# A fused decoder layer on one core: the parts of the mixing work reordered among the gathers

## The chip, the cores and the metric

The kernel runs on one core of a Trainium2 chip. The core has five engines that run their own instruction streams and meet at semaphores: TensorE (matrix products), VectorE, ScalarE, GpSimd, which issues the gathers, and SyncE, which issues the other loads. The metric is the device time of one execution in microseconds (us).

## The reference

One layer over 1024 tokens of width 1024. The mixer computes sliding-window attention (8 heads of 64, 2 key and value heads, window 128) and a chunkwise retention (4 heads of 128) from one projection of the input, gates the two branches, projects them and normalizes. The second half, PEER, picks 16 experts of 16384 for each of 8 heads and every token, gathers their rows and sums them.

```python
h = x @ w_in[l]
q_a, k_a, v_a, q_r, k_r, v_r, g_r, gate_a, gate_b = jnp.split(h, offsets, axis=-1)
...
merged = (jax.nn.sigmoid(gate_a) * (attn @ w_attn_branch[l])
          + jax.nn.sigmoid(gate_b) * (ret @ w_ret_branch[l]))
x = layer_norm(DEEPNORM_ALPHA * x + merged @ w_out[l], ln_mix_gain[l], ln_mix_bias[l])
y = peer(x, w_peer_query[l], peer_sub_keys[l], peer_down[l], peer_up[l])
x = layer_norm(DEEPNORM_ALPHA * x + y, ln_ffn_gain[l], ln_ffn_bias[l])
```

and within `peer`, for every token:

```python
half_vals, half_idx = lax.top_k(half_scores, PEER_TOPK)
top_scores, top_pos = lax.top_k(cand_scores, PEER_TOPK)
gates = jax.nn.softmax(top_scores, axis=-1).astype(x.dtype)
down = jnp.take(expert_down, eb, axis=0)
up = jnp.take(expert_up, eb, axis=0)
act = jax.nn.gelu(jnp.einsum("phkd,pd->phk", down, xb), approximate=False)
return jnp.einsum("phk,phkd->pd", gb * act, up)
```

## The kernel before, in words

The tokens are worked on in 4 blocks of 256 (two tiles of 128). A block has two kinds of work.

The gathers. A token needs 128 experts, and an expert's down and up rows lie side by side, 8 KB in all. GpSimd issues an indirect transfer (line 344) that brings one row for each of 128 pairs of token and expert, 1 MB. Two of these make a group; a block has 128 groups (`GROUPS`). The rows land in a ring of 10 buffers, that is five groups. For each group VectorE forms the dot products with the normed token (`dots`, line 1046), ScalarE applies the gelu and the gate weight and writes a diagonal (`weigh`, lines 444 to 454), and TensorE multiplies the diagonal with the up rows into an accumulator (`up`, line 666). GpSimd may write a buffer again only when `up` has read it.

The mixing. Everything that turns a block's input into its expert numbers is cut into parts (`PARTS`): the projections (`kv`, `qa`, `qr`, `kr`, `vr`, `gr`, `gate`), the attention (`scores`, `probs`, `turn`, `pv`), the retention (`ret_scores`, `ret_out`, `ret_turn`), the two branches (`branch`), the output projection (`out`), the norm and its transposition (`norm`, `x1turn`), and the ranking (`query`, `halves`, `pick`, `softmax`, `gates`, `publish`). Each engine has a generator (`mixer`) that walks through the same list and does its own share of each part. For block 0 the list runs alone, ahead of all gathers; this stretch is called the prologue. The mixing of blocks 1 to 3 is spread over groups 9 to 121 of the block before: `spread` (line 289) advances the generator until the parts done, measured by the cumulated weights `EFFORT`, keep up with the group number. The ranking of the second tile is held back and spread over the first groups of its own block (`TAIL`, at the groups in `TAIL_AT`).

What sets the order. On each engine the code order within a group is fixed: TensorE does the parts due in group g and then `up(g - 1)`; ScalarE does `weigh(g)`, then the parts due in g; VectorE does `dots(g)`, then the tail, then the parts due in g - 1. So a part that stands in group 48 on TensorE stands in 48 on ScalarE and in 49 on VectorE. The first parts (kv and the two qa) are taken earlier on TensorE. A wait in a part holds up everything behind it on that engine, the `weigh` or `up` of the gathers too.

Four banks of PSUM go round in the order of the parts (`USES`): a part on TensorE waits until its bank's former user has been read. Weights come through a ring of two buffers (`WRING`): SyncE loads pair n when the last use of pair n - 2 has ended (`LAST_USE`, line 315). Two consecutive branches share one pair, which is done with when the odd branch has run.

Lines of the helpers that the text speaks of: 520 and 525 are the projections, 538 the attention scores, 549 the turn, 559 the product with the values, 591 to 598 `ret_out`, 606 `ret_turn`, 617 the branch, 630 the output projection, 640 `x1turn`, 651 the half scores (all TensorE); 379 the exponent (ScalarE); 707 to 717 the ranking, 766 the last step of the attention scores, 776 the probabilities, 817 to 830 the norm of the retention output, 890 the last step of the norm, 983 the copies that lay out expert numbers (VectorE).

## Time and profile before

| | |
|---|---|
| median of 3 runs | 3300.92 us (3295.45 to 3305.49) |
| the profiled execution | 3298.05 us, its span 3295.9 us |
| mean granted clock of TensorE | 0.844 of full speed |
| TensorE busy | 2288.4 us, 69% of the span |
| VectorE busy | 2182.9 us, 66% |
| GpSimd busy | 1160.3 us, 35% |
| ScalarE busy | 807.9 us, 25% |
| moved by DMA | 1238.93 MB, 376 GB/s on average |

The busy shares are averages over two stretches of different kind: the prologue, in which no gathers run, and the loop, in which 1074 MB of gathered rows are moved. A wait is read as the idle time in front of an instruction, with the engine, tile and line that ended it behind the arrow.

### The profile page before, as it was taken

The page shows a single profiled execution, that of the slowest core. Times are in us where ns is not written, and L with a number is a line of the kernel's source. Part 1 is how long each engine was busy: PE and PEld are TensorE (multiplying, and loading weights), DVE is VectorE, ACT ScalarE, POOL GpSimd, SP SyncE. Part 2 cuts the span into 40 slices and gives each one's busy share as a digit, 9 for nine tenths or more (in the row PEclk, how much of TensorE's full clock was granted, in tenths as well). Part 3 has the DMA queues.
Part 4 walks back from the last instruction along what each step waited for, and adds up shares of the span by engine and source line. Part 5 has one row for each costly group of instructions (what it writes and reads, how often), then busy time and mean ns, then how long its engine had stood idle before and what let it go on. Part 6 is the DMA issues. An engine that isn't in the chain of part 4 may idle for free.

```text
span 3295.9 us, 36582 instructions
## 1 busy us (share of the span) xinstructions
PE 2288.4 (69%) x10624; PEld 1242.1 (38%) x10624; DVE 2182.9 (66%) x5201; ACT 807.9 (25%) x2952; POOL 1160.3 (35%) x1028
## 2 busy tenths in 40 slices
PE   8988457787677557787777566877867654455554
PEld 7877224554444224554534133544534200001000
DVE  2226787755578887756477878765567888756444
ACT  2001133222222224222222223322222222222222
POOL 0000333333343333434334443433343444445443
PEclk9999778999898778899978787999988777776777
DMA  4342899999999999999999999999999999999997
GB/s 167 115 153 89 343 377 380 421 421 421 404 416 408 409 378 353 419 421 421 421 398 421 401 415 354 404 421 421 418 400 421 374 422 421 417 421 408 422 421 320
DMA packets 170565, 1238.93 MB, mean 376 GB/s; under 512 B 18928, under 2 KB 19056, under 8 KB 20208
## 3 DMA queue, kind: packets, MB, share of 16 engines
q0 software_dynamic: 147456, 1073.81, 79.2%
q1 hardware_dynamic: 21744, 158.44, 12.1%
q10 hardware_dynamic: 1152, 4.19, 0.3%
q8 instruction: 90, 1.47, 0.2%
q14 instruction: 123, 1.01, 0.1%
HBM read 1232.17 MB, written 4.19 MB: 375 GB/s over the span
## 4 chain that ended last, share of the span: by engine, by line
DMA 39%; PE 24%; DVE 19%; issue 12%; ACT 4%; POOL 2%; DVEq 0%; POOLq 0%; ACTq 0%; SPq 0%
DMA rows<-rows_dram,expert 38%; PE ps L666 10%; PE ps L525 8%; DVE rows L1046 4%; POOL rows L344 2%; PE ps L520 2%; PE ps L630 2%; PE ps L617 1%; DVE rest L711 1%; DMA weights<-weights_dram 1%; DVE laid L991 1%; ACT diag L454 1%; DVE onehot L918 1%; DVE onehot L923 1%; DVE part_e L925 1%
## 5 line engine op out<-in xcount | busy, mean ns | idle before, releaser
L344 POOL DMA_INDIRECT rows<-rows_dram,expert x1024 | 1160.1, 1133 | 2101.5 <-PE ps L666 1485.8
L1046 DVE CUSTOM_DVE_ANT_0 rows<-rows,laid 128x1024 f32<-128x1024 f32 x1024 | 1226.6, 1224 | 726.6 <-DMA rows<-rows_dram,expert 697.5
L666 PE MATMUL ps<-rows,diag 128*32 128x512 f32 x4096 | 1089.7, 750 | 808.2 <-ACT diag L454 807.7
L666 PEld LDWEIGHTS ps<-rows,diag 128*32 128x32 f32 x4096 | 204.9, 125 | 1552.0 <-ACT diag L454 1119.1
L525 PE MATMUL ps<-xT,weights 128*128 128x256 f32 x2880 | 664.3, 390 | 29.6 <-DMA weights<-weights_dram 10.7
L525 PEld LDWEIGHTS ps<-xT,weights 128*128 128x128 f32 x2880 | 555.6, 196 | 183.1 <-issue 84.6
L444 ACT ACTIVATE hact<-hdot 128x2 f32<-128x2 f32 x512 | 103.9, 203 | 1883.0 <-DVE hdot L1046 1882.4
L454 ACT ACTIVATE diag<-const,hact 128x32 f32<-128x32 f32 x1024 | 272.8, 313 | 57.4 <-PE ps L666 41.3
L447 ACT ACTIVATE hact<-hact,gate 128x1 f32<-128x1 f32 x1024 | 245.6, 286 | 16.8
L630 PE MATMUL ps<-weights,merged 128*128 128x128 f32 x1024 | 125.6, 287 | 18.8 <-DVE merged L854 18.8
L520 PEld LDWEIGHTS ps<-weights,xT 128*128 128x128 f32 x1152 | 132.2, 194 | 15.3 <-issue 15.1
L630 PEld LDWEIGHTS ps<-weights,merged 128*128 128x128 f32 x1024 | 123.2, 203 | 31.9 <-DVE merged L854 22.5
L520 PE MATMUL ps<-weights,xT 128*128 128x128 f32 x1152 | 134.8, 278 | 0.0
L991 DVE COPY laid<-x 32x1024 f32<-32x1024 f32 x128 | 87.6, 685 | 2.2
L651 PE MATMUL ps<-keys,attnT 128*128 128x128 f32 x256 | 44.7, 328 | 57.3 <-ACT attnT L358 56.6
L1046 DVE DVE_READ_ACCUMULATOR2_ANT hdot<- 128x1 f32 x1024 | 84.2, 82 | 0.0
L651 PEld LDWEIGHTS ps<-keys,attnT 128*128 128x128 f32 x256 | 37.9, 227 | 83.5 <-ACT attnT L358 56.0
L851 DVE SCALAR_TENSOR_TENSOR pick8k<-pick8k,ps 128x512 f32<-128x512 f32 x32 | 21.9, 685 | 63.6 <-PE ps L617 63.4
L617 PE MATMUL ps<-attnT,weights 128*128 128x256 f32 x256 | 63.0, 389 | 0.9 <-ACT pick8k L415 0.9
L754 DVE SCALAR_TENSOR_TENSOR pick8k<-const,ps 128x256 f32<-128x256 f32 (+1 forms) x64 | 22.5, 401 | 57.5 <-PE ps L538 55.3
L617 PE MATMUL ps<-pick8k,weights 128*128 128x256 f32 x256 | 60.5, 379 | 0.0
L617 PEld LDWEIGHTS ps<-attnT,weights 128*128 128x128 f32 x256 | 46.6, 190 | 26.6 <-issue 18.8
(140 smaller groups left out, 1392.3 us busy)
## 6 DMA issues: line engine op xcount, KB each, us to landing
weights<-weights_dram SPq DMA_DIRECT2D x140, 1024.0 KB, 9.0
rows<-rows_dram,expert POOLq DMA_INDIRECT x1024, 16.2
xT<-xT_dram SPq DMA_DIRECT2D x4, 1024.0 KB, 7.0
x1n<-xn_dram SPq DMA_DIRECT2D x4, 1024.0 KB, 13.5
out_dram<-x ACTq DMA_DIRECT2D x8, 512.0 KB, 8.6
par<-par_dram SPq DMA_DIRECT2D x1, 2308.0 KB, 15.0
const<-const_dram SPq DMA_DIRECT2D x1, 730.0 KB, 8.1
keys<-keys_dram SPq DMA_DIRECT2D x1, 128.0 KB, 14.8
```

Of the source, the lines that this page charges most:

```text
L344: pool.indirect_dma_start(out=rows[:, buf].rearrange("p a d -> p (a d)"), out_offset=None, in_=rows_d, in_offset=bass.IndirectOffsetOnAxis ...
L444: act.activation(hact[:, g % DEPTH, :], hdot[:, g % DEPTH, :], ACT.Gelu).then_inc(gelu_done, 1)
L447: ins = act.activation(hact[:, g % DEPTH, i:i + 1], hact[:, g % DEPTH, i:i + 1], ACT.Copy, scale=gate[:, t, s0 + i:s0 + i + 1])
L454: ins = act.activation(diag[:, g % 2, i, :], fold, ACT.Copy, scale=hact[:, g % DEPTH, i:i + 1])
L520: last = pe.matmul(o, xT[:, k, t * P:t * P + P], w[:, u, k, :], start=k == 0, stop=k == KD - 1)
L525: last = pe.matmul(bank[:, u * NT:u * NT + NT], w[:, u, k, :], xT[:, k, :], start=k == 0, stop=k == KD - 1)
L617: last = pe.matmul(bank[:, side * NT:side * NT + NT], w[:, m % 2, side * 4 + k, :], src[:, k, :], start=k == 0, stop=k == 3)
L630: last = pe.matmul(o, merged[:, k, t * P:t * P + P], w[:, u, k, :], start=k == 0, stop=k == KD - 1)
L651: last = pe.matmul(bank[:, (t * 2 + half) * P:(t * 2 + half + 1) * P], queryT[:, half, t * P:t * P + P], keys[:, half, :], start=True, sto ...
L666: last = pe.matmul(acc[quadrant((s0 + i) % NQ), t, n * 512:n * 512 + 512], diag[:, g % 2, i, :], rows[:, buffer(g, i), 1, n * 512:n * 512 ...
L991: ins = dve.tensor_copy(laid[quadrant(s), c, :], x1[quadrant(c), t, :])
L1046: ins = dve.tensor_tensor_reduce(rows[:, buf, 0, :], rows[:, buf, 0, :], laid[:, first + i, :], 1.0, 0.0, ALU.mult, ALU.add, hdot[:, g % D ...
```

## The change

The list of parts is reordered. The exponent becomes a part of its own (`exp`), between `scores` and `probs`. Gates and branches alternate, one by one, where before two gates and two branches took turns. A head's query is projected one head ahead of its half scores, into one of two halves of the tile that holds the turned queries. The combination of the two half rankings becomes a part of its own (`combine`), in the tail too, which has 22 steps instead of 14 in a little more groups. ScalarE takes the parts due in group g - 1 instead of g, VectorE those of g - 2 instead of g - 1, and on VectorE the tail's step now follows the parts. The weights of the parts (`_EFFORT`) are new, so all parts move by some groups.

```diff
--- before.py
+++ after.py
@@ -54,29 +54,42 @@
 
 QUARTER = SLOTS // 4
 PARTS = (
-    [("kv",), ("qa", 0), ("qa", 1), ("scores", 0, 0), ("probs", 0, 0), ("qr", 0),
-     ("turn", 0, 0), ("scores", 0, 1), ("probs", 0, 1), ("qr", 1), ("pv", 0, 0), ("turn", 0, 1), ("scores", 1, 0),
-     ("probs", 1, 0), ("kr", 0), ("pv", 0, 1), ("turn", 1, 0), ("scores", 1, 1), ("probs", 1, 1), ("kr", 1),
-     ("pv", 1, 0), ("turn", 1, 1), ("vr", 0), ("pv", 1, 1), ("vr", 1),
-     ("gr", 0), ("ret_scores", 0), ("gr", 1), ("ret_out", 0), ("ret_scores", 1), ("gate", 0),
-     ("ret_turn", 0), ("ret_out", 1), ("gate", 1), ("ret_turn", 1)]
-    + [p for m in range(0, KD, 2)
-       for p in ([("gate", m), ("gate", m + 1)] if m else []) + [("branch", m), ("branch", m + 1)]]
-    + [("out", n) for n in range(4)] + [("norm", 0), ("norm", 1), ("x1turn", 0), ("x1turn", 1)]
-    + [p for h in range(PH) for p in [("query", h), ("halves", h)] + ([("pick", 0, h // 2)] if h % 2 else [])]
+    [("kv",), ("qa", 0), ("qa", 1), ("scores", 0, 0), ("qr", 0), ("exp", 0, 0), ("probs", 0, 0), ("qr", 1),
+     ("turn", 0, 0), ("scores", 0, 1), ("kr", 0), ("pv", 0, 0), ("exp", 0, 1), ("probs", 0, 1), ("kr", 1),
+     ("turn", 0, 1), ("scores", 1, 0), ("vr", 0), ("pv", 0, 1), ("exp", 1, 0), ("probs", 1, 0), ("vr", 1),
+     ("turn", 1, 0), ("scores", 1, 1), ("exp", 1, 1), ("pv", 1, 0), ("probs", 1, 1), ("turn", 1, 1), ("gr", 0),
+     ("pv", 1, 1), ("ret_scores", 0), ("gr", 1), ("ret_out", 0), ("ret_scores", 1), ("gate", 0),
+     ("ret_turn", 0), ("ret_out", 1), ("gate", 1), ("ret_turn", 1), ("branch", 0)]
+    + [p for m in range(1, KD) for p in ([("gate", m + 1)] if m + 1 < KD else []) + [("branch", m)]]
+    + [("out", n) for n in range(4)] + [("norm", 0), ("norm", 1), ("x1turn", 0), ("x1turn", 1), ("query", 0)]
+    + [p for h in range(PH) for p in ([("query", h + 1)] if h + 1 < PH else []) + [("halves", h), ("combine", h)]
+       + ([("pick", 0, h // 2)] if h % 2 else [])]
     + [("softmax", 0), ("gates", 0), ("publish",)]
 )
 
-TAIL = tuple([p for h in range(PH) for p in [("rank", h)] + ([("pick", 1, h // 2)] if h % 2 else [])] + [("softmax", 1), ("gates", 1)])
+TAIL = tuple([p for h in range(PH) for p in [("rank", h), ("combine", h)] + ([("pick", 1, h // 2)] if h % 2 else [])]
+             + [("softmax", 1), ("gates", 1)])
 HEAD = 5
-TAIL_AT = [HEAD + 3 * n for n in range(len(TAIL))]
+TAIL_AT = [HEAD + 9 * n // 4 for n in range(len(TAIL))]
 MIX_START = 9
 AHEAD = 3
 MIX_END = GROUPS - 7
 
-_EFFORT = dict.fromkeys(("kv", "qa", "qr", "kr", "vr", "gr", "gate", "out", "query"), 5) | dict.fromkeys(
-    ("branch", "ret_out", "norm"), 3) | dict.fromkeys(("scores", "halves", "pick"), 2)
-EFFORT = np.cumsum([_EFFORT.get(p[0], 1) for p in PARTS]).tolist()
+_EFFORT = {"kv": 6, "qa": 5, "qr": 5, "kr": 5, "vr": 5, "gr": 5, "gate": 5, "out": 5, "query": 5, "branch": 3, "ret_out": 4,
+           "ret_turn": 2, "ret_scores": 2, "scores": 2, "exp": 3, "probs": 3, "norm": 5, "halves": 3, "combine": 2, "pick": 3,
+           ("out", 0): 9, ("turn", 1, 1): 5, ("pv", 1, 1): 2, ("x1turn", 0): 7, ("query", 0): 7, ("scores", 0, 0): 5}
+EFFORT = np.cumsum([_EFFORT.get(p, _EFFORT.get(p[0], 1)) for p in PARTS]).tolist()
+
+
+
+def vector_group(part):
+
+    share = next(g for g in range(GROUPS) if EFFORT[PARTS.index(part)] * (MIX_END - MIX_START) <= EFFORT[-1] * (g - MIX_START + 1))
+    return share + 2
+
+
+
+assert TAIL_AT[TAIL.index(("rank", 3))] < vector_group(("vr", 0)) and TAIL_AT[TAIL.index(("rank", 7))] < vector_group(("gr", 0))
 
 PAIRS = [p for p in PARTS if p[0] in ("kv", "qa", "qr", "kr", "vr", "gr", "gate", "out", "query")
          or (p[0] == "branch" and p[1] % 2 == 0)]
@@ -86,7 +99,7 @@
 
 USES = []
 for _p in PARTS:
-    _n = {"scores": 2, "turn": 2, "ret_scores": 2, "ret_out": 2, "x1turn": 2, "norm": 0, "rank": 0, "pick": 0, "softmax": 0, "gates": 0, "probs": 0, "publish": 0}
+    _n = {"scores": 2, "turn": 2, "ret_scores": 2, "ret_out": 2, "x1turn": 2, "norm": 0, "rank": 0, "pick": 0, "combine": 0, "softmax": 0, "gates": 0, "exp": 0, "probs": 0, "publish": 0}
     USES += [(*_p, i) for i in range(_n.get(_p[0], 1))]
 USE_AT = {u: n for n, u in enumerate(USES)}
 
@@ -179,7 +192,7 @@
             vr[:, :, :].rearrange("p t n -> p (t n)"), swish.rearrange("p t n -> p (t n)"))]
         onehot = sb("onehot", [P, 2 * QUARTER, TOPK])
         cand = onehot[:, 0:QUARTER, :].rearrange("p s a -> p (s a)").rearrange("p (h c) -> p h c", h=2)
-        queryT = attnT[:, 0:2, :]
+        queryT = attnT[:, :, :].rearrange("p (h a) n -> p h a n", h=2)
         small = sb("small", [P, 32])
         stats = sb("stats", [P, RH, 6])
         mv = sb("mv", [P, RH, 2])
@@ -370,7 +383,7 @@
                         to = qrT if kind == "qr" else krT
                         copy(to[:, 2 * i:2 * i + 2, :].rearrange("p j n -> p (j n)"), (*part, 0), b,
                              P ** -0.5 if kind == "qr" else 1.0)
-                    elif kind == "scores":
+                    elif kind == "exp":
                         c, h = pos
                         n = c * KVH + h
                         lo = P if isinstance(b, int) and b == 0 and c == 0 else 0
@@ -430,7 +443,7 @@
                             act.wait_ge(experts_published, at(b, TILES, 0))
                         act.activation(kept_scores[h // 4][:, h % 4].rearrange("p a n -> p (a n)"), bank[:, 2 * NK:], ACT.Copy).then_inc(scores_kept, 1)
                     elif kind == "query":
-                        copy(queryT[:, :, :].rearrange("p a n -> p (a n)"), (*part, 0), b)
+                        copy(queryT[:, pos[0] % 2].rearrange("p a n -> p (a n)"), (*part, 0), b)
                     elif kind == "softmax":
                         t = pos[0]
                         act.wait_ge(gdiff_ready, at(b, TILES, t + 1))
@@ -468,7 +481,7 @@
                     if g in TAIL_AT:
                         next(tail)
                     if mix:
-                        spread(g, mix, done)
+                        spread(g - 1, mix, done)
                     if g == TGROUPS + 13:
                         store(b, 0)
 
@@ -649,7 +662,7 @@
                         for t in range(TILES):
                             for half in range(2):
                                 last = pe.matmul(bank[:, (t * 2 + half) * P:(t * 2 + half + 1) * P],
-                                                 queryT[:, half, t * P:t * P + P], keys[:, half, :],
+                                                 queryT[:, h % 2, half, t * P:t * P + P], keys[:, half, :],
                                                  start=True, stop=True)
                         last.then_inc(bank_full, 1)
                     yield
@@ -898,13 +911,15 @@
                             ins = top16(val[:, half, h, :], idx[:, half, h, :],
                                         bank[:, half * NK:(half + 1) * NK], rest[:, half, :])
                         ins.then_inc(emptied[bank_no(*part, 0)], 1)
-                        combine(h)
                     elif kind == "rank":
                         h = pos[0]
                         for half in range(2):
-                            top16(val[:, half, h, :], idx[:, half, h, :], kept_scores[h // 4][:, h % 4, half, :],
-                                  rest[:, half, :])
-                        combine(h)
+                            ins = top16(val[:, half, h, :], idx[:, half, h, :], kept_scores[h // 4][:, h % 4, half, :],
+                                        rest[:, half, :])
+                        ins.then_inc(step, 1)
+                        dve.wait_ge(step, count())
+                    elif kind == "combine":
+                        combine(pos[0])
                     elif kind == "pick":
 
                         t, q = pos
@@ -1031,7 +1046,7 @@
                 yield
 
 
-            MIX_STEPS, TAIL_STEPS, FIN_STEPS = 190, 114, 16
+            MIX_STEPS, TAIL_STEPS, FIN_STEPS = 190, 122, 16
 
             def dots(b, g):
 
@@ -1071,12 +1086,12 @@
                 for g in range(HEAD, GROUPS):
                     dots(b, g)
                     turn_over(b, g, mix is not None)
-                    if g in TAIL_AT:
-                        next(tail)
                     if g == MIX_START:
                         publish(b, 1)
                     if mix:
-                        spread(g - 1, mix, done)
+                        spread(g - 2, mix, done)
+                    if g in TAIL_AT:
+                        next(tail)
                     if g in (TGROUPS + 6, TGROUPS + 8, TGROUPS + 10):
                         next(output)
 
```

What stands on TensorE in the prologue after the second gate, of before (`weights` is the ring; `attnT` and `pick8k` are the two turned branches; line 525 is a gate, x16 one and x32 two of them, line 617 a branch):

```order
L525 MATMUL ps<-xT,weights 128x256 x16
L606 MATMUL ps<-const,ret 128x128 x4
L617 MATMUL ps<-attnT,weights 128x256 x4
L617 MATMUL ps<-pick8k,weights 128x256 x4
L617 MATMUL ps<-attnT,weights 128x256 x4
L617 MATMUL ps<-pick8k,weights 128x256 x4
L525 MATMUL ps<-xT,weights 128x256 x32
```

The same place of the changed kernel (538 is the gate, 619 the turn, 630 the branch there):

```order
L538 MATMUL ps<-xT,weights 128x256 x16
L619 MATMUL ps<-const,ret 128x128 x4
L630 MATMUL ps<-attnT,weights 128x256 x4
L630 MATMUL ps<-pick8k,weights 128x256 x4
L538 MATMUL ps<-xT,weights 128x256 x16
L630 MATMUL ps<-attnT,weights 128x256 x4
L630 MATMUL ps<-pick8k,weights 128x256 x4
L538 MATMUL ps<-xT,weights 128x256 x16
```

Two branches and two gates stood together; now each branch is followed by one gate, and the second branch of a pair directly by the gate that uses its buffer next. The loop has the same order, with `up` in between.

What stands on VectorE in the loop ahead of the statistics of the retention output, of before (line 983 with `gate` is the end of the tail, 792 and 797 the merge of the swish gate, 1046 the dots of two gathers, 817 the statistics):

```order
L983 COPY gate<-weighed 32x32 x16
L956 REGISTER_ALU
L788 REGISTER_ALU
L791 REGISTER_ALU
L792 SCALAR_TENSOR_TENSOR merged<-pick8k,ps 128x2x256
L795 REGISTER_ALU
L797 TENSOR_TENSOR merged<-merged,par 128x2x256
L1042 REGISTER_ALU
L1045 REGISTER_ALU
L1046 ISA rows,hdot<-rows,laid 128x1024
...
L817 BN_STATS stats<-ps 128x6 x4
```

The same place of the changed kernel (805 and 810 are the merge, 931 to 998 the last pick of the tail, 1061 the dots, 830 the statistics):

```order
L805 SCALAR_TENSOR_TENSOR merged<-pick8k,ps 128x2x256
L808 REGISTER_ALU
L810 TENSOR_TENSOR merged<-merged,par 128x2x256
...
L933 TENSOR_TENSOR onehot<-posf,const 128x1024
L935 REGISTER_ALU
L938 TENSOR_TENSOR onehot<-onehot,idxf 128x1024
L939 REGISTER_ALU
L940 TENSOR_REDUCE part_e<-onehot 128x64
...
L998 COPY expert<-ranked 32x32 x16
...
L830 BN_STATS stats<-ps 128x6 x4
```

The end of the tail stood there before; now its last pick does, and the end of the tail follows behind the statistics. The statistics were in group 46 on VectorE, with gate 0 in group 48 on TensorE; now both are in group 49.

What stands on TensorE at the end of the prologue, of before (525 a query, x16 one of them, 651 a head's half scores):

```order
L640 MATMUL ps<-const,x1n 128x128 x16
L525 MATMUL ps<-xT,weights 128x256 x16
L651 MATMUL ps<-keys,attnT 128x128 x4
L525 MATMUL ps<-xT,weights 128x256 x16
L651 MATMUL ps<-keys,attnT 128x128 x4
```

The same place of the changed kernel (538 a query, x32 two of them, 664 the half scores):

```order
L653 MATMUL ps<-const,x1n 128x128 x16
L538 MATMUL ps<-xT,weights 128x256 x32
L664 MATMUL ps<-keys,attnT 128x128 x4
L538 MATMUL ps<-xT,weights 128x256 x16
L664 MATMUL ps<-keys,attnT 128x128 x4
```

Two queries now stand ahead of the first half scores, where one did.

## Rows read from the trace of the kernel before

**Rows 1.** The page's slices of 82.4 us: what the DMA engines moved.

```profile
GB/s 167 115 153 89 343 377 380 421 421 421 404 416 408 409 378 353 419 421 421 421 398 421 401 415 354 404 421 421 418 400 421 374 422 421 417 421 408 422 421 320
```

**Rows 2.** Busy time by window: window, length, engines, TensorE's clock, DMA share, GB/s.

```profile
450.00:560.00 110.00, 78.23 (x343) 40.07 (x341) 85.97 (x235) 43.66 (x136) 37.05 (x35) 0.82 0.90 358
630.00:655.00 25.00, 18.38 (x104) 10.84 (x100) 19.20 (x54) 6.22 (x25) 9.18 (x10) 1.00 1.01 421
900.00:920.00 20.00, 17.77 (x97) 9.98 (x94) 14.24 (x26) 8.45 (x30) 10.54 (x8) 0.93 0.87 335
1200.00:1350.00 150.00, 106.84 (x505) 58.96 (x501) 115.79 (x313) 56.12 (x180) 47.48 (x47) 0.82 0.92 362
1975.00:2085.00 110.00, 81.19 (x348) 42.44 (x347) 86.61 (x239) 45.66 (x141) 34.96 (x35) 0.83 0.91 358
2610.00:2630.00 20.00, 13.62 (x46) 2.83 (x48) 17.84 (x42) 7.82 (x31) 8.95 (x7) 0.67 0.80 308
```

**Rows 3.** Waits summed: engine, tile, line, releaser: us in total, times, longest.

```profile
POOL rows L344 <- DVE expert L983: 346.1, 1, 346.1
ACT pick8k L379 <- DVE small L766: 90.0, 16, 11.6
PE ps L651 <- ACT attnT L358: 56.6, 26, 5.5
```

**Rows 4.** Timeline, ScalarE and TensorE in attention: start, us, instruction, idle before, releaser.

```profile
461.28 0.51 ACT L379 ACTIVATE pick8k<-pick8k,small 128x256 f32<-128x256 f32 x1 [10.88 <-DVE small L766]
466.09 3.47 PE L666 MATMUL ps<-rows,diag 128*32 128x512 f32 x8 [11.38 <-ACT diag L454]
```

**Rows 5.** Timeline, TensorE at the turn of the normed rows.

```profile
896.72 1.96 PE L640 MATMUL ps<-const,x1n 128*128 128x128 f32 x8 [9.80 <-DVE x1n L890]
```

**Rows 6.** Timeline, VectorE and TensorE around gate 0 in the loop.

```profile
632.65 0.89 DVE L817 BATCH_NORM_STATS2 stats<-ps 128x6 f32<-128x128 f32 x4
638.30 7.17 PE L525 MATMUL ps<-xT,weights 128*128 128x256 f32 x32 [2.30 <-DVE ret L830]
645.85 1.91 PE L666 MATMUL ps<-rows,diag 128*32 128x512 f32 x8
```

**Rows 7.** Timeline, TensorE and VectorE behind the last attention scores of the prologue.

```profile
67.50 7.17 PE L525 MATMUL ps<-xT,weights 128*128 128x256 f32 x32
74.61 1.93 PE L559 MATMUL ps<-pick8k,v 128*64 128x512 f32 x4
...
72.80 1.14 DVE L776 TENSOR_SCALAR pick8k<-pick8k,small 128x256 f32<-128x256 f32 x4
```

**Rows 8.** Timeline, TensorE's gates and branches in the prologue.

```profile
117.14 8.83 PE L525 MATMUL ps<-xT,weights 128*128 128x256 f32 x32 [3.59 <-DVE ret L830]
...
128.92 7.07 PE L525 MATMUL ps<-xT,weights 128*128 128x256 f32 x32
...
140.90 1.89 PE L617 MATMUL ps<-attnT,weights 128*128 128x256 f32 x8
142.63 1.89 PE L617 MATMUL ps<-pick8k,weights 128*128 128x256 f32 x8
144.36 13.98 PE L525 MATMUL ps<-xT,weights 128*128 128x256 f32 x64
```

**Rows 9.** Loads of weights, us 50 to 346, then 346 to 3200: count, KB, us to landing.

```profile
weights<-weights_dram SPq DMA_DIRECT2D x31, 1024.0 KB, 4.8
...
weights<-weights_dram SPq DMA_DIRECT2D x103, 1024.0 KB, 9.1
```

**Rows 10.** Timeline, TensorE and VectorE at the prologue's first ranking.

```profile
263.08 1.13 PE L651 MATMUL ps<-keys,attnT 128*128 128x128 f32 x8 [0.73 <-issue]
...
264.78 0.30 DVE L707 MAX8 val<-ps 128x8 f32<-128x128 f32 x1 [14.88 <-ACT vr L431]
...
273.52 0.30 DVE L707 MAX8 val<-ps 128x8 f32<-128x128 f32 x1 [1.67 <-ACT vr L431]
```

**Rows 11.** A window of the loop, and GpSimd's timeline in it.

```profile
820.00:850.00 30.00, 24.04 (x168) 18.50 (x168) 13.38 (x22) 4.87 (x20) 6.54 (x7) 0.77 1.01 413
...
841.58 0.94 POOL L344 DMA_INDIRECT rows<-rows_dram,expert  x1 [15.73 <-PE ps L666]
```

## The prediction

> **What bounds the kernel now.** I read first how the transfer rate runs over the span, then busy times by window, then the waits summed by cause, and last the timeline at the places where the rate falls. The slices [rows 1] show two parts. In the first four slices the memory system moves 89 to 167 GB/s: block 0's mixing runs alone, and the first gather waits 346.1 us for its expert numbers [rows 3]. After that most slices stand at 421 or 422 GB/s. I take 421 as the ceiling, since no slice is above 422, so only time below it can be won in the loop. The windows [rows 2] show where it is lost: attention of block 1's mixing, 110 us at 358 GB/s, is 110 x (1 - 358/421) = 16.5 us lost; the same stretch of the next two blocks gives 21.0 and 16.5, in all 54. The norm and turn of the mixed rows lose 20 x (1 - 335/421) = 4.1 in the window shown, which stands for three such: 12 in all. A block's end loses up to 20 x (1 - 308/421) = 5.4.
>
> The cause in attention: ScalarE's exponents wait for VectorE's scores, 90.0 us in 16 waits [rows 3]. Four of these are in each mixing. At 461.28 ScalarE has stood 10.88 us at the exponent [rows 4]; the weights for the next up-projection are queued behind it, TensorE waits 11.38, and rows are freed late, so the gathers run dry. At the norm, TensorE stands 9.80 us for the normed row at 896.72 [rows 5], with an up-projection behind it.
>
> **What goes.** In the new order three of a block's four exponents come two groups after VectorE's scores (ScalarE in group 20 against VectorE in 18 for the first), so the scores are done when ScalarE comes to them. The fourth is in the scores' own group and stands with the new waits below. I count all 54. The second turn of the normed rows was in the group of its norm on VectorE; now it is one group behind, the first three: -12. Together -66. The queries one head ahead take away TensorE's 56.6 us of waits for their copies [rows 3], but those windows run at full rate, so in the loop I count nothing.
>
> By row, the eight matmuls of the up-projection behind the 11.38 us wait took 3.47 us [rows 4], against 1.91 at 645.85 [rows 6]. The Trainium skill (TensorE: Matmul & The Clock Gate, HAM oscillation) says that waits on transfers put the matmuls behind them at the lower clock; by it, twelve waits gone would give back a further 12 x 1.56 = 18.7 us. The trace agrees on the slow up-projection, but its time lies inside the windows already counted, so nothing is added.
>
> **What comes in the prologue** (block 0's mixing, with no gathers to hide behind).
>
> Weights. Two buffers serve them in turn, and a pair of branches shares one tile. Before, two gates stood between two pairs of branches. Now branch and gate alternate: gate 3, 5 and 7 use the buffer of a branch pair whose last use is the branch immediately ahead of them, so their load is issued only then. A load lands 4.8 us after issue in this stretch [rows 9]: 3 x 4.8 = 14.4. Gates 4 and 6 are loaded after gate 3 and 5, with one branch as cover, 144.36 - 140.90 = 3.46 [rows 8]: 2 x 1.34 = 2.7. Together +17.1; nothing else is beside it. The bounds are 14 and 20.
>
> A 1 MB load of the Trainium skill's table (DMA: Bandwidth & Descriptors, Bandwidth) takes 6.15 us; by that the sum would be 3 x 6.15 + 2 x 2.69 = 23.8. The trace has 4.8, and that is used.
>
> Clock. The gate behind a 3.59 us idle took 8.83 us, an undisturbed one 7.07 [rows 8]. Three gates behind longer idles: 3 x 1.76 = +5.3 (0 to 8).
>
> The last turn of attention. Its scores end near 67.5, its probabilities at 72.80 + 1.14 = 73.94 [rows 7], 6.4 us later. Before, a 7.17 us matmul (half of the keys) lay in that time. Now only one 64x512 product of 1.93 does: 6.4 - 1.9 = +4.5.
>
> Queries. TensorE now runs query 1 (7.07) before the first head's half scores [rows 10], so VectorE's first ranking starts not at 264.78 but at 263.08 - 0.73 + 7.07 + 1.13 + 0.57 = 271.1, 6.4 later. From there VectorE has no idle but the 1.67 at 273.52, of which 0.6 goes: +5.8. The first gather waits for this chain's end.
>
> Prologue: 17.1 + 5.3 + 4.5 + 5.8 = +32.7, bounds 22 and 39.
>
> **What comes in the loop.**
>
> Gate 0. Its bank is the one that VectorE frees when it has scaled the first half of the retention output. Before, VectorE did that in group 46 and gate 0 stood in group 48; TensorE waited 2.30 us, at full rate [rows 2, 6]. Now both are in group 49, and one more group of ranking work (the last pick, about 8 us) stands on VectorE two groups before. From VectorE's first statistics to the start of gate 0 it is 638.30 - 632.65 = 5.7 us [rows 6], and two dots of 1.2 stand ahead: gate 0 starts no sooner than 8 us after group 49's rows land, 13 after group 48's (two gathers of 1.05 MB at 421 GB/s are 5.0 us). With the pick's 8 us not yet worked off, it is up to 4 later. Behind it are 7.17 us of gate and 1.91 of up-projection before group 48's rows are free: 22 to 26 us after landing. An exponent wait now costs 54/12 = 4.5 on average; this wait is as long as the longest of these and has a 7.17 us matmul behind it, so I take twice that, 9 per block. Bounds: 0, as the 2.30 us wait now, and 21.0, as a whole attention stretch.
>
> Other waits. Turns, scores and the last exponent now meet VectorE in the same group or one group later in four places (groups 22, 29, 36 to 38, 40). I take 4 per block, about one exponent wait; bounds 0 and 18, four of them.
>
> Weights in the loop. A load lands 9.1 us after issue [rows 9]. Two groups lie between branch 1 and gate 3, and they pass in 10 us or more when gathers set the pace, but in 2 x 1.91 when TensorE is late. Behind gate 0 it is late. I take 4 per block; bounds 0 and 15.8, three times (9.1 - 3.8).
>
> Sum: 17 per block, three blocks, +51; the bounds of all three do not come together, and I keep 3 and 28 per block. At a block's end VectorE's work is one group later, against the deepest loss of 5.4 there now: +2 per block, +6 (0 to 15).
>
> **The sum.** The profiled execution took 3298.05 us, with a span of 3295.9; it lies 2.9 under the median of 3300.92 and inside the runs' 3295.45 to 3305.49. 3298.05 - 66 + 32.7 + 51 + 6 = 3321.8. Forecast: 3322, slower by 0.6%. This measurement can tell about 0.3% (10 us) from no change.
>
> **The rivals.**
>
> Slack in the ring (faster). The ring holds rows of five groups, so an up-projection that ends late need not starve the gathers: at 841.58 GpSimd had stood 15.73 us for it, and the 30 us around lost only 30 x (1 - 413/421) = 0.6 [rows 11]. If the new waits stay inside that, they cost 3 per block: 3298 - 66 + 32.7 + 9 + 0 = 3274. It decides at gate 0, at about these 16 us of GpSimd's standing. For it: the 2.30 us wait of today, at 421 GB/s. Against it: group 47's rows are freed about when group 48's land, so by the 22 to 26 us above GpSimd would stand 20 or more. Chance 0.20.
>
> Half of the waits (no difference). The new waits cost 8 to 11 per block, as when gate 0 alone loses: 3298 - 66 + 32.7 + 30 + 3 = 3298. For it: TensorE has slack behind group 55, so the weights come in time. Chance 0.18.
>
> TensorE as the bound behind gate 0 (far slower). Gate and branch now stand in groups 49 to 72 instead of 48 to 77; a late TensorE finds each of three gates' weights late too and doesn't catch up: 30 per block, 3298 - 66 + 32.7 + 90 + 10 = 3365. Against it: 8 gates of 7.07, 8 branches of 3.46 and 24 up-projections of 1.91 are 130 us, and 24 groups of rows at 421 GB/s take 120 us before any weights. Chance 0.12.
>
> The forecast itself, with new waits of 11 to 24 per block: 0.50. That the exponents still wait, so that the 54 stay, I hold to be excluded by the distance of two groups.
>
> **How the numbers follow.** Faster by over 0.3% is the first rival, 0.20. Within 0.3% is the second, 0.18. Slower is the forecast and the third rival, 0.62. The range reaches from the first rival's 3274 nearly to the third's: 3274 to 3358. The forecast's own range, from 11 and 24 per block and the prologue's bounds, is 3300 to 3345.
>
> **What would show it.** Right: the waits of the exponents for the scores fall from 90.0 us to a few; the first gather is issued near 379 instead of 346; TensorE shows waits for weights at three gates of the prologue, near 4.8 us each, with slower matmuls behind; in each loop block the rate is 421 through attention and through the norm, and falls behind gate 0, where TensorE's wait for the scaled retention output is near 10 us. Wrong: a first gather at 360 or earlier would put the prologue's terms down; full rate in the stretch of groups 48 to 60 would show the slack of the ring, and the kernel would be faster.

## The result and the profile after

The changed kernel takes 3381.07 us (3372.08 to 3385.89, 4 runs), against 3300.78 us in the same runs: the ratio is 1.024, with an interval of 1.0225 to 1.0256. It is slower by 80 us, where 21 were forecast. The profiled execution took 3385.89 us, with a span of 3383.0; that is 87.1 over the span of before, and the two stretches share it: the first gather is issued 38.5 us later, the loop takes 48.6 us longer.

The page of the changed kernel, the slices (84.6 us each) and two shares of the chain that ended last:

```profile
span 3383.0 us, 36603 instructions
...
GB/s 175 87 125 112 200 422 415 382 355 376 414 421 413 389 410 421 370 360 359 406 417 420 390 411 420 378 375 372 401 416 421 394 384 421 421 415 413 421 422 324
...
DMA 36%; PE 33%; DVE 16%; issue 10%; POOL 2%; ACT 2%; DVEq 0%; POOLq 0%; ACTq 0%; SPq 0%
```

The dips at the norm and in attention [rows 1] are replaced by wider ones, three slices long, a little later in each block. TensorE has 33% of the chain; on the page of before it has 24%. The first window of [rows 2] in the changed kernel, and three behind it (window, length, busy time of the engines, TensorE's clock, DMA share, GB/s):

```profile
450.00:560.00 110.00, 75.79 (x308) 37.18 (x308) 86.26 (x220) 38.33 (x134) 41.94 (x36) 0.83 1.01 421
600.00:640.00 40.00, 17.96 (x85) 7.51 (x86) 30.41 (x73) 15.01 (x50) 9.70 (x11) 0.66 0.86 351
640.00:700.00 60.00, 42.20 (x268) 28.55 (x268) 48.77 (x131) 12.96 (x46) 19.43 (x18) 0.86 0.90 364
700.00:770.00 70.00, 56.09 (x256) 37.44 (x256) 40.72 (x99) 16.95 (x62) 24.49 (x21) 0.88 0.93 368
```

Attention runs at 421 now, where 358 stood. The loss is behind it. The waits of the changed kernel, summed (engine, tile, line, releaser: us, times, longest):

```profile
POOL rows L357 <- DVE expert L998: 384.7, 1, 384.7
ACT diag L467 <- PE ps L679: 289.7, 75, 11.1
PE ps L538 <- DMA weights<-weights_dram: 106.0, 22, 8.6
PE ps L538 <- DVE ret L843: 52.5, 4, 16.3
PE ps L562 <- DVE pick8k L789: 48.6, 12, 12.3
PE ps L551 <- DVE vr L796: 27.0, 3, 9.4
ACT pick8k L392 <- DVE small L779: 3.8, 1, 3.8
```

The exponents' wait fell from 90.0 [rows 3] to 3.8, as the change meant. In its place TensorE waits: for weights, for the scaled retention output (gate 0), for the last probabilities and for the copied values ahead of the last scores. ScalarE's 289.7 us for TensorE say that TensorE is the one that is late; in the kernel before it was 41.3:

```profile
ACT diag L454 <- PE ps L666: 41.3, 43, 2.1
```

Where the rows don't say it, losses by group below are worked out from the trace's transfer records: the time between the gather issues of two groups, less the bytes landed in between at 421 GB/s. In us, three blocks summed:

| groups | before | changed |
|---|---|---|
| prologue, first gather issued at | 346.6 | 385.1 |
| 20 to 38, attention | 53.8 | 4.4 |
| 38 to 46, last scores and last turn | 0.5 | 25.0 |
| 46 to 56, gate 0 | 0.4 | 24.1 |
| 56 to 76, gates and branches | 0.1 | 48.2 |
| 86 to 96, turn of the normed rows | 12.8 | 2.0 |
| 106 to 118, ranking | 0.1 | 5.0 |
| 118 to the next block's 9 | 18.3 | 24.9 |

### The profile page after: what moved, and what is told of

Same layout as the page of the kernel before. It is cut to its first block, busy times and chain, and to the rows that moved or that the text cites. A ratio compares the mean times of both kernels' runs of the same rounds, so it can differ in the third digit from the quotient of the medians.

```text
span 3383.0 us, 36603 instructions
## 1 busy us (share of the span) xinstructions
PE 2310.8 (68%) x10624; PEld 1261.9 (37%) x10624; DVE 2187.7 (65%) x5201; ACT 801.4 (24%) x2952; POOL 1170.0 (35%) x1028
## 4 chain that ended last, share of the span: by engine, by line
DMA 36%; PE 33%; DVE 16%; issue 10%; POOL 2%; ACT 2%; DVEq 0%; POOLq 0%; ACTq 0%; SPq 0%
DMA rows<-rows_dram,expert 31%; PE ps L538 14%; PE ps L679 9%; DVE rows L1061 5%; DMA weights<-weights_dram 5%; PE ps L630 3%; PE ps L533 3%; POOL rows L357 2%; PE ps L643 2%; DVE laid L1006 1%; PE ps L551 1%; DVE expert L998 1%; ACT diag L467 1%; DVE rest L724 1%; DVE onehot L933 1%
## 5 line engine op out<-in xcount | busy, mean ns | idle before, releaser
L679 PE MATMUL ps<-rows,diag 128*32 128x512 f32 x4096 | 1071.7, 736 | 743.5 <-ACT diag L467 743.0
L538 PE MATMUL ps<-xT,weights 128*128 128x256 f32 x2880 | 700.6, 405 | 178.8 <-DMA weights<-weights_dram 106.0
L538 PEld LDWEIGHTS ps<-xT,weights 128*128 128x128 f32 x2880 | 580.4, 204 | 339.6 <-DMA weights<-weights_dram 111.0
L467 ACT ACTIVATE diag<-const,hact 128x32 f32<-128x32 f32 x1024 | 272.7, 313 | 304.6 <-PE ps L679 289.7
L643 PEld LDWEIGHTS ps<-weights,merged 128*128 128x128 f32 x1024 | 115.3, 192 | 12.6 <-issue 10.0
L643 PE MATMUL ps<-weights,merged 128*128 128x128 f32 x1024 | 117.8, 276 | 1.4 <-DVE merged L867 1.4
L551 PE MATMUL ps<-kT,merged 64*128 64x256 f32 x128 | 42.1, 478 | 40.3 <-DVE vr L796 27.0
L630 PEld LDWEIGHTS ps<-attnT,weights 128*128 128x128 f32 x256 | 49.8, 203 | 42.0 <-issue 17.1
L562 PE MATMUL ps<-const,pick8k 128*128 128x128 f32 x128 | 20.8, 315 | 48.6 <-DVE pick8k L789 48.6
L630 PEld LDWEIGHTS ps<-pick8k,weights 128*128 128x128 f32 x256 | 50.7, 198 | 7.6
```

Of the source, the lines that this page charges most:

```text
L467: ins = act.activation(diag[:, g % 2, i, :], fold, ACT.Copy, scale=hact[:, g % DEPTH, i:i + 1])
L538: last = pe.matmul(bank[:, u * NT:u * NT + NT], w[:, u, k, :], xT[:, k, :], start=k == 0, stop=k == KD - 1)
L551: last = pe.matmul(bank[:, j * NT:(j + 1) * NT], qT[half, 2 * i + j, c * P:c * P + P], kT[half, c:c + 2, :].rearrange("p a n -> p (a n)"), ...
L630: last = pe.matmul(bank[:, side * NT:side * NT + NT], w[:, m % 2, side * 4 + k, :], src[:, k, :], start=k == 0, stop=k == 3)
L643: last = pe.matmul(o, merged[:, k, t * P:t * P + P], w[:, u, k, :], start=k == 0, stop=k == KD - 1)
L679: last = pe.matmul(acc[quadrant((s0 + i) % NQ), t, n * 512:n * 512 + 512], diag[:, g % 2, i, :], rows[:, buffer(g, i), 1, n * 512:n * 512 ...
```

## The experiments

**Gates and branches in pairs again.**

```diff
-     ("ret_turn", 0), ("ret_out", 1), ("gate", 1), ("ret_turn", 1), ("branch", 0)]
-    + [p for m in range(1, KD) for p in ([("gate", m + 1)] if m + 1 < KD else []) + [("branch", m)]]
+     ("ret_turn", 0), ("ret_out", 1), ("gate", 1), ("ret_turn", 1)]
+    + [p for m in range(0, KD, 2)
+       for p in ([("gate", m), ("gate", m + 1)] if m else []) + [("branch", m), ("branch", m + 1)]]
```

> The changed kernel with one thing undone: two gates and two branches take turns again, as before. The changed kernel took 3381 us; its first gather was issued at 385 us, and it lost 16, 19 and 13 us per block to low transfer rate in groups 56 to 76. Theory A (the weights ring: gates 3, 5 and 7 are loaded only when the branch ahead of them has run): the five waits for weights in the prologue (17.3 us) and the slow gates behind them (7.3 us) go, so the first gather is issued near 360; in the loop the loss in groups 56 to 76 falls from 48 us in all to under 12. Total near 3381 - 25 - 40 = 3316. Theory B (TensorE is simply late behind gate 0 and pulls the lateness through groups 56 to 76, whatever the order of gates and branches): the prologue gains the same 25, but the loop keeps 35 us or more of the 48. Total near 3350.

Measured: 3313.11 us, 1.0037 (1.0026 to 1.0047) of before. The first gather is issued at 357.7, and groups 56 to 76 lose 1.5 us in three blocks instead of 48.2. Theory A. Its waits, TensorE's timeline at gate 0 and the window behind it:

```profile
POOL rows L358 <- DVE expert L999: 357.3, 1, 357.3
PE ps L539 <- DMA weights<-weights_dram: 10.5, 4, 8.1
```

```profile
658.06 9.56 PE L539 MATMUL ps<-xT,weights 128*128 128x256 f32 x32 [16.32 <-DVE ret L844]
```

```profile
700.00:770.00 70.00, 67.49 (x315) 43.85 (x312) 40.12 (x66) 14.50 (x56) 27.97 (x25) 1.00 1.01 420
```

Gate 0 is just as late as in the changed kernel (16.32 us against 16.31), but with the weights of the gates behind it landed in time TensorE works 67.49 of the 70 us from 700 on and the rate is full. So taking the alternation out of the changed kernel gives back 68 of the 80 us: 27 in the prologue and the rest in the loop.

**Gate 0 two groups later.**

```diff
-           ("out", 0): 9, ("turn", 1, 1): 5, ...
+           ("out", 0): 5, ("out", 1): 4, ("out", 2): 4, ("ret_turn", 1): 1, ("gate", 0): 12, ("turn", 1, 1): 5, ...
```

> The changed kernel with gate 0 two groups later (group 51 on TensorE instead of 49, so two groups behind VectorE's part that frees its bank); out 0 to 2 give the room back, nothing else moves. Theory A (the weights ring makes its own loss): TensorE's wait for the scaled retention output falls from 52 us in 4 waits to a few, the loss of 8 us per block in groups 46 to 56 goes, and the loss behind it in the gates and branches stays at 12 us or more per block: 3381 - 24 = 3357, prologue unchanged at 385. Theory B (the later loss is lateness inherited from gate 0): both go, 3381 - 24 - 40 = 3317.

Measured: 3358.01 us, 1.0167 (1.0144 to 1.0191). The loss in groups 46 to 56 is gone, and 45.0 us stay in 56 to 76: by the numbers theory A. But they need not all be the late loads' own, since the edit made another wait. Two rows of its sums and one of TensorE's timeline:

```profile
PE ps L619 <- DVE ret L848: 21.2, 3, 7.4
PE ps L538 <- DVE ret L843: 7.6, 4, 3.6
```

```profile
721.16 1.12 PE L619 MATMUL ps<-const,ret 128*128 128x128 f32 x4 [6.65 <-DVE ret L848]
```

Gate 0's wait fell from 52.5 to 7.6; the second turn of the retention (line 619), squeezed for it, waits instead, 21.2 us in three waits, of which the timeline shows one. TensorE is late again when it comes to the gates.

**Queries not ahead.**

```diff
-    + [("out", n) for n in range(4)] + [("norm", 0), ("norm", 1), ("x1turn", 0), ("x1turn", 1), ("query", 0)]
-    + [p for h in range(PH) for p in ([("query", h + 1)] if h + 1 < PH else []) + [("halves", h), ("combine", h)]
+    + [("out", n) for n in range(4)] + [("norm", 0), ("norm", 1), ("x1turn", 0), ("x1turn", 1)]
+    + [p for h in range(PH) for p in [("query", h), ("halves", h), ("combine", h)]
```

> The changed kernel with the queries in the old order, each directly ahead of its own half scores. Theory A (VectorE ends the prologue, and a query ahead only delays its first ranking): the first gather is issued 6 us earlier, near 379; TensorE's waits for the query copies come back in the loop, some 50 us in all, and cost nothing: 3375. Theory B (these waits delay up-projections): 6 us earlier, but the rate falls in groups 90 to 118 and the loop loses 3 us or more per block more there: 3384 or above.

Measured: 3381.2 us, the changed kernel's time. The prologue gains 4.6 us (380.5), and groups 106 to 118 lose 13.8 us instead of 5.0:

```profile
PE ps L664 <- ACT attnT L371: 143.0, 31, 11.2
```

By the loss in those groups, 3 us more per block, theory B: in this schedule the waits for the query copies come to 143.0 us (56.6 before [rows 3]) and are paid for. But the time lies between the two theories, since block ends lose 16.6 us instead of 24.9, which neither had, and attention 8.8 instead of 4.4. In all, queries ahead cost in the prologue about what they give in the loop.

**VectorE one group behind.**

```diff
-TAIL_AT = [HEAD + 9 * n // 4 for n in range(len(TAIL))]
+TAIL_AT = [HEAD + 13 * n // 6 for n in range(len(TAIL))]
-    return share + 2
+    return share + 1
-                        spread(g - 2, mix, done)
+                        spread(g - 1, mix, done)
```

> The changed kernel with VectorE one group behind TensorE, as before, instead of two (ScalarE stays one behind; the tail's steps are 13/6 groups apart instead of 9/4, so that the tail keeps ahead of the tiles it shares). Theory A (the second group of distance makes the waits in groups 36 to 53 and gives nothing to the exponents): attention stays at full rate, gate 0's wait falls to a few us, the 8 us per block in groups 38 to 46 halve, block ends gain 2 per block: 3381 - 24 - 12 - 6 = 3339, with the loss at the gates and branches, 56 to 76, still 10 us or more per block. Theory B (the exponents need both groups): the loss in groups 20 to 38 comes back at 10 us or more per block, 3370 or above.

Measured: 3358.72 us, 1.0166 (1.0147 to 1.0186), between the two. The exponents still don't wait (3.8 us), so they don't need VectorE's second group, against theory B. Groups 38 to 56 lose 23.2 us instead of 49.1, but the last ten groups of the blocks lose 34.4 instead of 14.8, which theory A had the other way round; about 7 of these 20 us come back in the first nine groups of the next blocks. Why a block's end is dearer with VectorE nearer to TensorE was not settled.

What theory A said of the gates came true: gate 0's wait falls from 52.5 to 11.9 us (10.4 in the kernel before), and still groups 56 to 76 lose 39.7 us of the 48.2. Branch 0 waits here as it does in the changed kernel, for ScalarE's copy of the turned retention:

```profile
PE ps L630 <- ACT pick8k L428: 16.8, 4, 6.0
...
PE ps L538 <- DVE ret L843: 11.9, 4, 3.6
```

So most of the loss among the gates does not need the wait at gate 0.

**Pairs and gate 0 together**, the first and the second edit.

> The changed kernel with the gates and branches in pairs and gate 0 two groups later, both together. With pairs alone it took 3313 us and still lost 7.4 to 8.0 us per block at gate 0 (groups 46 to 56), while gate 0 alone later gave 23 us. Theory A (the two costs add): the loss at gate 0 goes and none comes back in groups 56 to 76: 3313 - 23 = 3290. Theory B (what gate 0 loses is given back by the denser gates and output projections behind it): 3305 or above.

Measured: 3305.91 us, 1.0004 (0.9994 to 1.0013): nearer to theory B. Gate 0 loses nothing now, but 13.3 us come back in groups 56 to 76 and 7.5 in 76 to 86. Where, its sums say:

```profile
PE ps L644 <- DVE merged L868: 32.2, 4, 10.3
PE ps L620 <- DVE ret L849: 17.9, 3, 6.5
```

These are the first output projection and the second turn of the retention, the parts whose weights were cut to give gate 0 its room.

**Room for the last scores and the last turn too**, on top of the pairs.

```diff
-           ("out", 0): 9, ("turn", 1, 1): 5, ...
+           ("out", 0): 5, ("out", 1): 4, ("out", 2): 4, ("ret_turn", 1): 1, ("gate", 0): 12, ("turn", 1, 1): 11, ("scores", 1, 1): 6, ...
```

> The kernel with pairs and gate 0 later, and besides the last scores of attention one group later and the last turn three groups later (effort 6 instead of 2 and 11 instead of 5; all parts behind them move one or two groups, and all a little closer together). Theory A (the 8 us per block in groups 38 to 46 are TensorE's waits for the copied values ahead of the last scores and for the last probabilities): these two waits (27 and 49 us in the changed kernel) fall to a third, and the loss of 25 us in three blocks goes: 3290 - 25 = 3265. Theory B (the retention parts, closer now to their neighbours, lose as much again): 3285 or above.

Measured: 3311.38 us, 1.0012 (1.0003 to 1.0022). Groups 38 to 46 lose 2.6 us instead of 26.7, so the two waits together were their cause; groups 56 to 96 lose 53 instead of 21. Theory B: the retention's second output and second turn (lines 605 and 620) wait, as it said, and further down the list the first output projection and the turn of the normed rows wait more:

```profile
PE ps L644 <- DVE merged L868: 47.3, 4, 15.4
PE ps L654 <- DVE x1n L904: 37.2, 8, 9.8
PE ps L620 <- DVE ret L849: 18.3, 3, 6.4
PE ps L605 <- DVE merged L825: 17.7, 3, 6.2
```

**The kernel before with the alternation alone**, the first edit the other way round.

> The kernel before with one part of the change alone: gates and branches alternate. The kernel before took 3300.5 us and has no loss at gate 0. Theory A (the weights ring costs in the loop by itself, 9 us loads behind two groups): the prologue loses 25 us (three waits near 4.9, two near 1.3, slow gates behind), and the loop 8 us or more per block in groups 53 to 78: 3300 + 25 + 24 = 3350 or above. Theory B (in the loop a late load only costs where TensorE is late already, as behind gate 0 in the changed kernel): the prologue loses the same, the loop under 3 us per block: 3325 to 3334.

Measured: 3335.66 us, 1.0086 (1.0069 to 1.0103). The first gather is issued at 372.0, 25.4 later than in the kernel before, and groups 56 to 76 lose 7.6 us in three blocks: theory B. Attention loses about as before (58.6 against 53.8). So in the order of before the late loads cost the prologue and little else, although TensorE waits for them in the loop as well; the row of the loop alone:

```profile
PE ps L524 <- DMA weights<-weights_dram: 43.4, 12, 7.3
```

**Pairs, and new weights for all parts.** Only the numbers of `_EFFORT` change, some 37 of them; a few tell the kind:

```diff
+_EFFORT |= {('turn', 0, 0): 3, ('scores', 0, 1): 3, ('vr', 1): 6, ('turn', 1, 0): 5, ('turn', 1, 1): 8,
+            ('ret_out', 0): 5, ('ret_scores', 1): 3, ('branch', 0): 5, ('branch', 3): 7, ('gate', 5): 1,
+            ('out', 0): 7, ('out', 1): 7, ('norm', 0): 3, ('norm', 1): 3, ('x1turn', 0): 8,
...
```

> The changed kernel with the gates and branches in pairs and new weights for the parts (only numbers), chosen so that every part on TensorE stands at least one group behind the part of VectorE or ScalarE that it waits for; order, tail and lags are unchanged. Pairs alone took 3313 us with a first gather at 358 and lost 26 us in groups 38 to 46 and 23 us at gate 0; the two kernels that gave gate 0 and the last turn room took it from the second turn of the retention and the first output projection, and lost it again there (13 and 20 us). Theory A (a wait is only moved if the room is taken from another pair of parts; with one group between all pairs the losses vanish): groups 38 to 86 lose under 3 us per block, 3313 - 26 - 23 = 3264 to 3272. Theory B (one group is not enough room when VectorE is behind with its ranking): 3 us or more per block stay at each of two places, 3285 or above.

Measured: 3285.21 us, 0.9939 (0.9922 to 0.9955): faster than before by 0.6%, at the edge of theory B. Groups 38 to 46 lose nothing, 46 to 56 9.5 us, 56 to 76 6.4 and 86 to 96 8.1, in three blocks; groups 9 to 20 now lose 9.2 instead of 1.8. Two waits are left behind attention, at the turn of the normed rows and at gate 0:

```profile
PE ps L655 <- DVE x1n L905: 35.8, 8, 9.8
...
PE ps L540 <- DVE ret L845: 25.5, 4, 7.5
```

**The same weights of parts, gates and branches alternating.**

> The same new weights for the parts as in the kernel above, but gates and branches alternate, as in the changed kernel: the two differ by this order alone, and here no part is late behind gate 0. Theory A (late weights cost in the loop only what a late TensorE makes of them): the prologue is 25 to 27 us longer, the loop loses under 4 us per block more: 27 to 39 us above the kernel above, near 3300. Theory B (the alternation costs in the loop by itself, as the 12 to 15 us per block in the run with gate 0 later suggest): 10 us or more per block more in groups 56 to 76: 57 us or more above it, 3322 or above.

Measured: 3346.09 us, 1.0127 (1.011 to 1.0144), 61 us over the run above. 25 of them are the prologue (385.2 against 359.8); groups 56 to 76 lose 31.3 us instead of 6.4, groups 76 to 86 11.6 instead of 0. That is 8.3 and 3.9 us more per block, so theory B holds with the second stretch taken in: with these weights for the parts the alternation costs in the loop too, where in the order of before it cost 7.6.

**The alternation in the order of before, gates nearer to their branches.**

```diff
+_EFFORT |= {("gate", m): 3 for m in range(2, KD)} | {("branch", m): 5 for m in range(6)}
```

> The kernel before with alternating gates and branches, and each of the gates 2 to 7 nearer to the branch ahead of it (gates weigh 3 instead of 5, branches 0 to 5 weigh 5 instead of 3): gates 3 and 7 stand one group behind the branch that frees their buffer, where the run with alternation alone has them two behind; the sum and all other parts stay. That run took 3335.7 us and lost 2 to 4 us per block in groups 56 to 76. Theory A (what counts in the loop is the distance from branch to gate, against a load of 9 us and groups of 5 to 6 us): the loss there rises to 7 us or more per block: 3336 + 12 = 3348 or above. Theory B (distance does not matter while TensorE is not late; in the changed kernel the losses came from the packed schedule behind gate 0): it stays under 4 us per block: 3333 to 3340.

Measured: 3334.26 us, 1.0082 (1.0066 to 1.0099); groups 56 to 76 lose 7.8 us: theory B. The distance from branch to gate doesn't decide here. What differs is seen where both kernels meet the same wait, at gate 3 of block 0's loop. First the run above (alternating, new weights for the parts): VectorE's dots of the group whose up-projection stands next, the gate, that up-projection, the next gather, and the window:

```profile
737.82 1.22 DVE L1062 CUSTOM_DVE_ANT_0 rows<-rows,laid 128x1024 f32<-128x1024 f32 x1 [1.26 <-DMA rows<-rows_dram,expert]
...
750.55 9.93 PE L539 MATMUL ps<-xT,weights 128*128 128x256 f32 x32 [7.53 <-DMA weights<-weights_dram]
760.42 1.94 PE L680 MATMUL ps<-rows,diag 128*32 128x512 f32 x16
...
763.45 1.04 POOL L358 DMA_INDIRECT rows<-rows_dram,expert  x1 [22.35 <-issue]
```

```profile
745.00:775.00 30.00, 24.42 (x112) 17.84 (x112) 19.29 (x30) 4.00 (x17) 9.27 (x8) 0.83 0.76 296
```

and the same of this run, in the order of before:

```profile
729.17 1.23 DVE L1046 CUSTOM_DVE_ANT_0 rows<-rows,laid 128x1024 f32<-128x1024 f32 x1 [1.15 <-DMA rows<-rows_dram,expert]
...
737.23 10.23 PE L525 MATMUL ps<-xT,weights 128*128 128x256 f32 x32 [7.33 <-DMA weights<-weights_dram]
747.39 1.94 PE L666 MATMUL ps<-rows,diag 128*32 128x512 f32 x16
...
750.13 0.96 POOL L344 DMA_INDIRECT rows<-rows_dram,expert  x1 [16.45 <-PE ps L666]
```

```profile
735.00:765.00 30.00, 27.10 (x116) 18.60 (x118) 16.83 (x27) 5.35 (x21) 5.86 (x6) 0.86 1.01 410
```

The waits are alike, 7.53 and 7.33 us, and so are the slow gates behind them. But from the last dot's end to the up-projection it is 760.42 - 739.04 = 21.4 us in the one and 747.39 - 730.40 = 17.0 in the other: TensorE was 4.4 us further behind when it came to the gate. GpSimd stands 22.35 us and 16.45 us, and the rate is 296 against 410. At these two places the wait costs what goes beyond the ring's slack, and in the first the slack was spent already. In the changed kernel the same stretch, from the last dot's end to the up-projection behind its gate 3, is 763.64 - 737.18 = 26.5 us.

**Two steps more on the fast one.** `vr 1` behind the last scores, and weights of the parts chosen again.

```diff
-     ("turn", 0, 1), ("scores", 1, 0), ("vr", 0), ("pv", 0, 1), ("exp", 1, 0), ("probs", 1, 0), ("vr", 1),
-     ("turn", 1, 0), ("scores", 1, 1), ("exp", 1, 1), ("pv", 1, 0), ("probs", 1, 1), ("turn", 1, 1), ("gr", 0),
+     ("turn", 0, 1), ("scores", 1, 0), ("vr", 0), ("pv", 0, 1), ("exp", 1, 0), ("probs", 1, 0),
+     ("turn", 1, 0), ("scores", 1, 1), ("vr", 1), ("exp", 1, 1), ("pv", 1, 0), ("probs", 1, 1), ("turn", 1, 1), ("gr", 0),
```

> The kernel with pairs and spaced parts (3285 us) with two more steps: the second half of the retention values (vr 1) stands behind the last attention scores instead of ahead of them, so that it covers the wait for the last probabilities in the prologue, and the weights of the parts are chosen again, with two groups instead of one between gate 0, the last turn and the turn of the normed rows and what they wait for. Theory A: the prologue gains 7 us (first gather near 352), groups 9 to 20 gain 3 and groups 46 to 66 and 86 to 96 gain 6 of 8 per block: 3285 - 7 - 25 = 3253 to 3262. Theory B (the room is again taken from others, since 112 groups hold all parts): the prologue's 7 alone: 3275 to 3282.

Measured: 3280.8 us, 0.9927 (0.9913 to 0.9941), the fastest kernel here: 4 us under the run with spaced parts, at theory B's end. The prologue gained nothing (361.9). The wait for the last probabilities went one turn forward, as a row of its prologue shows:

```profile
83.37 1.59 PE L564 MATMUL ps<-const,pick8k 128*128 128x128 f32 x8 [4.46 <-DVE pick8k L791]
```

In the loop gate 0, the gates and the branches lose nothing any more, and groups 9 to 20 lose 2.3 us instead of 9.2; but groups 38 to 46 lose 16.7 and block ends 24.0 instead of 19.0. The room was again taken from others, as theory B has it.

## Why the prediction was wrong, point by point

- What goes: right in its mechanism. 66 were counted; attention and the turn of the normed rows gave back 60.2 (from 66.6 to 6.4). VectorE's second group gave the exponents nothing; whether they need ScalarE one group behind, now that they are a part of their own, was not run.
- The prologue: 32.7 forecast, 38.5 measured. The weights' term held to 0.2 us, 17.3 against 17.1, the wait for the last probabilities too, 4.55 against 4.5. TensorE's timeline of the changed kernel's prologue, the last turn of attention and the gates 3 to 7:

```profile
95.39 1.97 PE L562 MATMUL ps<-const,pick8k 128*128 128x128 f32 x8 [4.55 <-DVE pick8k L789]
97.15 9.02 PE L533 MATMUL ps<-weights,xT 128*128 128x128 f32 x64
...
163.57 9.83 PE L538 MATMUL ps<-xT,weights 128*128 128x256 f32 x32 [4.90 <-DMA weights<-weights_dram]
...
178.20 7.17 PE L538 MATMUL ps<-xT,weights 128*128 128x256 f32 x32 [1.34 <-DMA weights<-weights_dram]
...
193.69 10.13 PE L538 MATMUL ps<-xT,weights 128*128 128x256 f32 x32 [4.87 <-DMA weights<-weights_dram]
...
208.65 7.17 PE L538 MATMUL ps<-xT,weights 128*128 128x256 f32 x32 [1.38 <-DMA weights<-weights_dram]
...
224.11 8.59 PE L538 MATMUL ps<-xT,weights 128*128 128x256 f32 x32 [4.83 <-DMA weights<-weights_dram]
```

  The clock's term was too small: the three gates behind long waits took 9.83 + 10.13 + 8.59 - 3 x 7.07 = 7.3 us more, not 5.3, and the matmuls behind the 4.55 us wait were slow too (9.02 where 7.31 was usual), which the sum had left out. The granted clock was 0.72, 0.70 and 0.83 of full speed in these three gates and 0.80 in the matmuls behind the 4.55 us wait; in the gates behind 1.34 and 1.38 us it was 1.00. The Trainium skill (TensorE: Matmul & The Clock Gate, HAM oscillation) has matmuls run slow behind waits on transfers; the trace agrees for the long ones. The sum by the Trainium skill's 6.15 us for 1 MB (DMA: Bandwidth & Descriptors, Bandwidth, a table of loads issued from GpSimd; these are issued by SyncE) would have been 23.8; the measurement has 17.3. The queries' term held: VectorE's first ranking waits 21.45 us where it waited 14.88 [rows 10], 6.6 more against 6.4. The run without queries ahead got back 4.6.

```profile
304.28 0.30 DVE L720 MAX8 val<-ps 128x8 f32<-128x128 f32 x1 [21.45 <-ACT vr L444]
```

- Gate 0: forecast 9 per block, measured 8.0. TensorE waited 16.31 us where the sum had about 10; GpSimd stood 22.61, where it said 20 or more. The price, twice an average exponent wait, was a guess, and that it came near although the wait was 6 us longer is in part luck. The changed kernel's timeline:

```profile
687.30 9.10 PE L538 MATMUL ps<-xT,weights 128*128 128x256 f32 x32 [16.31 <-DVE ret L843]
...
699.06 0.94 POOL L357 DMA_INDIRECT rows<-rows_dram,expert  x1 [22.61 <-PE ps L679]
```

- Other waits: forecast 4 per block for four places, measured 8 for two of them. This term was mis-sized. Each of the two parts stands one group ahead of the part of VectorE that it waits for; TensorE stood 9.32 and 11.35 us there, as long as the longest exponent waits, and I had priced all four together as one average wait:

```profile
608.91 2.07 PE L551 MATMUL ps<-kT,merged 64*128 64x256 f32 x4 [9.32 <-DVE vr L796]
...
633.07 1.97 PE L562 MATMUL ps<-const,pick8k 128*128 128x128 f32 x8 [11.35 <-DVE pick8k L789]
```

- Weights in the loop: forecast 4 per block, measured 16. This is the step that failed. I kept both ends of its range, 0 and 15.8, took 4, and said that the bounds of the terms do not come together. They didn't: gate 0 and the other waits, at 8 each, stayed far below theirs of 21 and 18. But this term reached its upper bound by itself, and the sum of 32 per block lies over the 28 that I kept. TensorE is late when it comes to gate 3. It has waited at gate 0, and again at branch 0, for ScalarE's copy of the turned retention, a wait that the sum had not. So the late load meets it without slack, and the gate behind the load is slow:

```profile
723.14 3.78 PE L630 MATMUL ps<-attnT,weights 128*128 128x256 f32 x8 [4.76 <-ACT pick8k L428]
...
753.69 10.02 PE L538 MATMUL ps<-xT,weights 128*128 128x256 f32 x32 [7.76 <-DMA weights<-weights_dram]
```

  With pairs the same gate 0 wait cost its 8 us and nothing behind it; with the alternation in the order of before, 43.4 us of waits for weights cost 7.6. Together they cost 72. Gate 0 is not what makes the loads dear: with its wait nearly gone, 39.7 us (VectorE one group behind) and 45.0 us (gate 0 later) of the 48.2 stayed.
- Block ends: forecast +6, measured +6.6. Ranking, groups 106 to 118, +5, was not in the sum.
- Added up, the misses are 5.8 us in what goes, 5.8 in the prologue, -2.9 at gate 0, 13 in the other waits, 36 in the weights, 0.6 at the block ends and 5 in the ranking: 63 us, where the profiled execution lies 64 over the forecast.
- The rivals: the first, slack in the ring, fell; GpSimd stood beyond it at gate 0, as its own point of decision says. The third came nearest, with 30 per block against 32 measured in groups 38 to 76; 24 of these are behind gate 0, where it put them all. What I held against it, that TensorE's work of 130 us fits into 24 groups, counted work and left out waits.

The pairs bring back 27 of the 38.5 us of the prologue, and pairs and distances together bring the loop back, so that the alternation costs both is shown by runs. Why it costs so much more in the loop of the new order is in part argued. TensorE's lateness is read at a few places; but in every alternating run of the new order the eight branches also stand closer together, 17 groups from the first to the last against 23 or 24 in the order of before, and no run tells the two apart. Not settled either is why a block's end lost 20 us more with VectorE one group behind.

## What to carry to other kernels

With a ring of two, look for every user whose buffer is freed by the step right ahead of it: its load is bare, and where nothing else runs the bare time is simply added up. In a pipeline with slack, price waits by the lateness that they find, not one by one: two that each fit the slack need not fit it together. And room between two parts comes from two others; list all distances before moving one.

## What was not expected of the hardware

The matmuls behind a wait differ in what they pay, although the waits are of nearly one length. Behind 4.83, 4.90 and 4.87 us of idle, gates took 8.59, 9.83 and 10.13 us, that is 1.5 to 3.1 us more than the 7.07 of an undisturbed one; behind 1.34 us a gate took 7.17. The granted clock tells them apart: it was 0.83, 0.72 and 0.70 of full speed in the three, and 1.00 in the fourth. With the levels of 1.2 and 2.4 GHz these means come to 2.9, 5.5 and 6.1 us of each gate at 1.2 GHz (an estimate, for the first 2 x (1 - 0.83) x 8.59), and half of that is about what each took longer. A price for the clock taken from one row (1.76) was too low by up to 1.3 us.
